# Halves of x and y, uc ahead of the last channel tiles, another order of ff1 and ff2, and new places in SBUF

## What was changed

The first two x tiles are loaded and made in halves; `x_make` of one half now finishes (high part, low part) before the next half begins, on VectorE and ScalarE. `x_square` 0 moves behind `split` 1, `x_square` 1 and 2 behind the `x_make` of tiles 2 and 3, and the `x_make` of tiles 2 and 3 behind the `drain` of value tiles 0 and 1. The product uc goes ahead of the halves of the last two channel tiles. y is turned and scaled in two halves, and the ub products follow these halves. In the MLP, ff2[0] and ff2[1] stand between parts of ff1. Several tensors get other places in SBUF: one weight place at 176 comes free with the gate gb, in place of one at 104 that came free with `y_products` 3; `tok` has one buffer instead of two. The last weight piece is loaded in two halves.

```diff
-    then(("x_make", 0), ("split", 0), ("x_square", 0), ("x_make", 1), ("v_half", (v[0], 0)), ("x_square", 1),
-         ("v_half", (v[1], 0)), ("split", 1), ("x_make", 2), ("v_half", (v[0], 1)), ("x_sum", 0), ("drain", v[0]),
-         ("x_square", 2), ("x_make", 3), ("v_half", (v[1], 1)), ("x_sum", 1), ("drain", v[1]), ("x_square", 3),
+    then(("x_make", (0, 0)), ("split", 0), ("x_make", (1, 0)), ("v_half", (v[0], 0)), ("x_make", (0, 1)),
+         ("v_half", (v[1], 0)), ("x_make", (1, 1)), ("split", 1), ("x_square", 0), ("v_half", (v[0], 1)), ("x_sum", 0),
+         ("drain", v[0]), ("x_make", (2, 0)), ("x_make", (2, 1)), ("x_square", 1), ("v_half", (v[1], 1)), ("x_sum", 1),
+         ("drain", v[1]), ("x_make", (3, 0)), ("x_make", (3, 1)), ("x_square", 2), ("x_square", 3),
...
+    own(uc, 0)
+    own(uc, 1)
+    drain(uc)
     then(("x_half", (xs[6], 0)), ("x_turn", 5), ("x_half", (xs[7], 0)), ("x_half", (xs[6], 1)), ("drain", xs[6]),
          ("conv", xs[6]), ("silu", 8), ("x_half", (xs[7], 1)), ("drain", xs[7]))
-    own(uc, 0, ("x_turn", 6), ("conv", xs[7]), ("silu", 9), ("y_products", 2))
-    own(uc, 1, ("x_turn", 7), ("y_sum", 0))
-    own(ua, 0, ("y_products", 3), ("y_sum", 1), ("drain", uc), ("y_turn", 0), ("y_norm", 0))
-    own(ua, 1)
-    drain(ua)
-    used = rows("w_out", W_ROW["ub"], 0, (0, 1, 2, 3))
+    own(ua, 0, ("x_turn", 6), ("conv", xs[7]), ("silu", 9), ("y_sum", 0))
+    own(ua, 1, ("y_products", 2))
+    drain(ua, ("x_turn", 7), ("y_turn", 0))
+    used = rows("w_out", W_ROW["ub"], 0, (0, 2, 1, 3))
     ub = [tile("ub", j, used) for j in range(2)]
     used = rows("w_merge", 0, 0, (0, 2, 1, 3))
     merge = [tile("merge", j, used) for j in range(2)]
-    own(ub[0], 0)
+    own(ub[0], 0, ("y_products", 3), ("y_sum", 1), ("y_norm", 0))
+    own(ub[1], 0, ("y_turn", 1))
     own(ub[0], 1)
     drain(ub[0])
-    own(ub[1], 0, ("m_turn", 0))
-    own(ub[1], 1)
+    own(ub[1], 1, ("m_turn", 0))
...
+    ff1 = [pair("ff1", i, "w_ff1", 0, D * i, (0, 2, 1, 3)) for i in range(2)]
+    early = rows("w_ff1", 0, 2 * D, (0, 1))
     ff2 = [pair("ff2", 0, "w_ff2", 0, 0)]
-    for i in range(1, 3):
-        ff1.append(pair("ff1", i + 1, "w_ff1", 0, D * (i + 1)))
-        ff2.append(pair("ff2", i, "w_ff2", D * i, 0))
-    ff2.append(pair("ff2", 3, "w_ff2", 3 * D, 0))
+    ff1.append(tile("ff1", 2, early + rows("w_ff1", 0, 2 * D, (2, 3))))
+    ff2.append(pair("ff2", 1, "w_ff2", D, 0))
+    ff1.append(pair("ff1", 3, "w_ff1", 0, 3 * D))
+    ff2 += [pair("ff2", i, "w_ff2", D * i, 0) for i in range(2, 4)]
     own(ff1[0], 0, ("h2", 1))
     own(ff1[1], 0)
     own(ff1[0], 1)
     drain(ff1[0])
     own(ff1[1], 1, ("f_turn", 0))
     drain(ff1[1])
-    own(ff2[0], 0, ("f_turn", 1), ("r2", 0))
-    own(ff2[0], 1)
-    for i in range(2, 4):
-        own(ff1[i], 0)
-        own(ff1[i], 1)
-        drain(ff1[i])
-        own(ff2[i - 1], 0, ("f_turn", i))
-        own(ff2[i - 1], 1)
+    own(ff1[2], 0, ("f_turn", 1))
+    own(ff2[0], 0)
+    own(ff2[0], 1, ("r2", 0))
+    own(ff1[2], 1)
+    drain(ff1[2])
+    own(ff2[1], 0, ("f_turn", 2))
+    own(ff2[1], 1)
+    own(ff1[3], 0)
+    own(ff1[3], 1)
+    drain(ff1[3])
+    own(ff2[2], 0, ("f_turn", 3))
+    own(ff2[2], 1)
     own(ff2[3], 0)
...
-             "pv": main_before(("swa_pv", 0)) - 1, "cb": main_before(("cb", 0)) - 1, "state": main_before(("y_products", 3)) - 1}
+             "pv": main_before(("swa_pv", 0)) - 1, "cb": main_before(("cb", 0)) - 1,
+             "own": CLOSED[tile_of("gb")]}
 RAW_AT = [(0, "start", None), (8, "start", None), (16, "start", None), (24, "start", None), (32, "start", None),
           (56, "start", None), (128, "start", BEFORE_SB - 1), (136, "start", BEFORE_SB - 1),
-          (186, "start", UC_BEGUN - 1), (96, "dt", B_MADE - 1), (104, "dt", B_MADE - 1),
+          (192, "start", Y_BEGUN - 1), (96, "dt", B_MADE - 1), (104, "dt", B_MADE - 1),
           (112, "scored", None), (136, "summed", None), (120, "attention", None), (128, "attention", None),
-          (148, "bias", None), (157.5, "pv", None), (166, "cb", None),
+          (148, "bias", None), (157.5, "pv", None), (166, "cb", None), (176, "own", None),
           (48, "split", None), (40, "window", None), (64, "window_half", None), (72, "window", None),
-          (80, "window_half", None), (88, "window", None), (104, "state", None)]
+          (80, "window_half", None), (88, "window", None)]
...
-        tok = [at("tok%d" % i, a, [T]) for i, a in enumerate((144, 146))]
-        wrow = at("wrow", 176, [512])
-        x_own = at("x_own", 174, [512])
+        tok = at("tok", 144, [T])
+        wrow = at("wrow", 106, [512])
+        x_own = at("x_own", 104, [512])
...
-        gates = [at("gates%d" % b, 178 + 2 * b, [512]) for b in range(3)]
-        zs = at("zs", 184, [512])
-        yout = at("yout", 184, [512])
-        y = at("y", 186, [512])
-        y_sq = at("y_sq", 188, [512])
-        merged = at("merged", 190, [512])
-        ub = at("ub", 192, [512])
-        hown = at("hown", 194, [KT, OWN])
-        oc = at("oc", 196, [PAIRS, OWN])
-        oa = at("oa", 197, [PAIRS, OWN])
+        gates = [at("gates%d" % b, 184 + 2 * b, [512]) for b in range(3)]
+        zs = at("zs", 190, [512])
+        yout = at("yout", 190, [512])
+        y = at("y", 192, [512])
+        y_sq = at("y_sq", 194, [512])
+        merged = at("merged", 146, [512])
+        ub = at("ub", 198, [512])
+        hown = at("hown", 178, [KT, OWN])
+        oc = at("oc", 200, [PAIRS, OWN])
+        oa = at("oa", 201, [PAIRS, OWN])
         yT = at("yT", 144, [4, 2, OWN])
-        mT = at("mT", 146, [4, 2, OWN])
-        h2T = at("h2T", 184, [4, 2, OWN])
-        fr = [at("fr%d" % i, 188 + 4 * i, [512]) for i in range(2)]
+        mT = at("mT", 192, [4, 2, OWN])
+        h2T = at("h2T", 190, [4, 2, OWN])
+        fr = [at("fr%d" % i, 194 + 4 * i, [512]) for i in range(2)]
...
-                if n < 2:
-                    sy.dma_start(raw[s][:, 0:HALF], ins["weights"][n, :, 0:HALF]).then_inc(half_in[n], 16)
+                if n < 2 or n == len(PIECES) - 1:
+                    sy.dma_start(raw[s][:, 0:HALF], ins["weights"][n, :, 0:HALF]).then_inc(
+                        half_in[n] if n < 2 else last_half_in, 16)
...
-            load_x(0)
+            load_x_half(0, 0, x_lower_in[0])
             load_piece(0)
-            load_x(1)
+            load_x_half(1, 0, x_lower_in[1])
+            load_x_half(0, 1, x_in[0])
+            load_x_half(1, 1, x_in[1])
             load_piece(1)
             load_x(2)
...
                 elif kind == "x_make":
-                    for half in range(2):
-                        feats = slice(4 * half, 4 * half + 4)
-                        a.wait_ge(h_made, 2 * k + half + 1)
-                        a.activation(hH[:, feats, P * k:P * k + P], hf[:, k, feats, :], ACT.Copy).then_inc(h_hi, 1)
+                    t, half = k
+                    feats = slice(4 * half, 4 * half + 4)
+                    a.wait_ge(h_made, X_MAKES.index(k) + 1)
+                    a.activation(hH[:, feats, P * t:P * t + P], hf[:, t, feats, :], ACT.Copy).then_inc(h_hi, 1)
...
                 elif kind == "x_make":
-                    v.wait_ge(x_in[k], 16)
-                    for half in range(2):
-                        feats = slice(4 * half, 4 * half + 4)
-                        w = vec[:, V_MIX + 4 * half:V_MIX + 4 * half + 4].unsqueeze(2).broadcast_to([P, 4, P])
-                        v.tensor_tensor(hf[:, k, feats, :], xin[k][:, feats, :], w, ALU.mult).then_inc(h_made, 1)
-                    for half in range(2):
-                        feats = slice(4 * half, 4 * half + 4)
-                        v.wait_ge(h_hi, 2 * k + half + 1)
-                        v.tensor_tensor(hL[:, feats, P * k:P * k + P], hf[:, k, feats, :],
-                                        hH[:, feats, P * k:P * k + P].bitcast(F32), ALU.subtract).then_inc(h_lo, 1)
+                    t, half = k
+                    feats = slice(4 * half, 4 * half + 4)
+                    w = vec[:, V_MIX + 4 * half:V_MIX + 4 * half + 4].unsqueeze(2).broadcast_to([P, 4, P])
+                    v.wait_ge(x_lower_in[t] if t < 2 and half == 0 else x_in[t], 16)
+                    v.tensor_tensor(hf[:, t, feats, :], xin[t][:, feats, :], w, ALU.mult).then_inc(h_made, 1)
+                    v.wait_ge(h_hi, X_MAKES.index(k) + 1)
+                    v.tensor_tensor(hL[:, feats, P * t:P * t + P], hf[:, t, feats, :],
+                                    hH[:, feats, P * t:P * t + P].bitcast(F32), ALU.subtract).then_inc(h_lo, 1)
...
-                        if ci < 2:
-                            v.wait_ge(*((q_turned, 1) if ci else (dt_product, 2)))
-                        v.tensor_tensor(tok[ci % 2][:, :], BANKS[b], rrow[:, :], ALU.mult).then_inc(bank_read[b], 1)
+                        v.wait_ge(*((conv_sum, ci) if ci else (q_turned, 1)))
```

(108 more changed lines are left out.)

## The program it belongs to

```python
h = rms_norm(x, norm_mix_w)
qa, ka, va, z, xbc, dt_raw, qs, ks_, vs, gate_logits = split_cols(h @ w_in)
oa = swa_sink_attention(qa, ka, va, sinks, rel_bias)
ob = ssd_mixer(z, xbc, dt_raw, conv_w, conv_b, dt_bias, a_log, d_skip, ssd_norm_w)
    # conv + silu on xbc, chunked scan, y * silu(z), a norm over each of two groups of 512 columns
oc = stick_breaking_attention(qs, ks_, vs)
gates = sigmoid(gate_logits)
ua, ub, uc = oa @ wo[:512], ob @ wo[512:1536], oc @ wo[1536:]
x = x + (gates[0] * ua + gates[1] * ub + gates[2] * uc) @ w_merge
h = rms_norm(x, norm_ffn_w)
x = x + square(relu(h @ w_ff1)) @ w_ff2
return rms_norm(x, final_norm_w)      # D_MODEL 1024, D_FF 4096, float32
```

## Where the time went without the edit

| | |
|---|---|
| median of 3 runs | 296.64 us (296.44 to 296.87) |
| profiled execution, its time | 294.74 us |
| its span, slowest core | 293.0 us (cores 289.1 to 293.0) |
| TensorE busy | 261.9 us (89%) |
| VectorE, ScalarE busy | 124.2, 83.8 us |
| HBM read over the span | 81.75 MB, 280 GB/s |
| DMA in 150 to 170, 170 to 180, 180 to 190 us | 354, 81, 290 GB/s |
| DMA in 210 to 280 us | 312 to 362 GB/s |
| TensorE idle ahead of the ff2 products after ff1[1], and of `r2` | 0.69 and 1.29 us |
| TensorE idle ahead of `y_products` 2 and of `y_turn` | 1.2 and 1.4 us |
| TensorE idle in the last stretch, for weights | 3.1 us in four waits |

### One profiled run, no edit

The page is one execution under the profiler, slowest core; times in us unless marked ns, Lnnn a source line. Parts: engine busy times, 40 slices in busy tenths (PEclk is TensorE's granted clock), DMA queues, the critical chain, the costliest instruction groups (busy, mean ns, idle before and its releaser), DMA issues.

```text
span 293.0 us, 3570 instructions; the slowest of 8 cores (289.1 to 293.0 us)
## 1 busy us (share of the span) xinstructions
PE 261.9 (89%) x1439; PEld 158.1 (54%) x1439; DVE 124.2 (42%) x225; ACT 83.8 (29%) x119; POOL 18.7 (6%) x47
## 2 busy tenths in 40 slices
PE   0289999999999999999999999988999988999861
PEld 0268756467557766666858877734553323333220
DVE  0696544144455473363867686367331000000002
ACT  1553343106475644554143321120000010000001
POOL 1000157000010101000000000000000000000000
PEclk9999999999999999999999999999999999999999
DMA  5999944999798734799999936699999999999941
GB/s 111 276 370 327 349 173 140 299 289 329 284 347 254 293 119 174 286 332 305 300 344 344 353 127 245 244 299 315 278 378 309 352 324 353 347 343 339 348 188 37
DMA packets 13104, 82.25 MB, mean 281 GB/s; under 512 B 1528, under 2 KB 2336, under 8 KB 3744
## 3 DMA queue, kind: packets, MB, share of 16 engines
q1 hardware_dynamic: 13008, 81.89, 83.2%
q10 hardware_dynamic: 80, 0.13, 0.1%
HBM read 81.75 MB, written 0.27 MB: 280 GB/s over the span
## 4 chain that ended last, share of the span: by engine, by line
PE 59%; issue 29%; DVE 4%; DMA 3%; ACT 2%; POOL 1%; SPq 0%; POOLq 0%; ACTq 0%
PE pj L1153 26%; PE pj L1141 12%; PE pj L1216 7%; DMA raw<-weights 3%; PE pj L1164 2%; PE mx L1356 1%; PE mx L1365 1%; PE mx L1289 1%; PE mx L1297 1%; PE mx L1302 1%; DVE w_lo L815 1%; DVE xsT L794 1%; PE mx L1315 1%; PE mx L1241 1%; PE mx L1347 1%
## 5 line engine op out<-in xcount | busy, mean ns | idle before, releaser
L1153 PE MATMUL pj<-hH,w_hi 128*128 128x512 f32 x112 | 45.2, 403 | 0.0
L1153 PE MATMUL pj<-hH,w_lo 128*128 128x512 f32 x112 | 43.7, 391 | 0.0
L1153 PE MATMUL pj<-hL,w_hi 128*128 128x512 f32 x112 | 43.7, 390 | 0.0
L1141 PE MATMUL pj<-raw,hown 128*64 128x512 f32 x160 | 36.5, 598 | 0.0
L1141 PE MATMUL mx<-raw,fT 128*64 128x512 f32 x128 | 29.8, 599 | 3.8 <-DMA raw<-weights 3.1
L815 DVE TENSOR_TENSOR w_lo<-raw,w_hi 128x1024 fp32r<-128x1024 f32 x22 | 26.3, 1234 | 12.1 <-ACT w_hi L657 12.1
L1141 PE MATMUL pj<-raw,h2T 128*64 128x512 f32 x128 | 28.2, 593 | 0.6 <-issue 0.6
L794 DVE SCALAR_TENSOR_TENSOR xsT<-tok,cols,xsT 128x509 f32<-128x509 f32 (+2 forms) x30 | 22.5, 749 | 9.2 <-ACT xsT L643 8.5
L1153 PEld LDWEIGHTS pj<-hH,w_hi 128*128 128x128 f32 x112 | 21.0, 188 | 7.6 <-issue 3.6
L1216 PE MATMUL pj<-w_hi,hH 128*128 128x512 f32 x32 | 11.0, 425 | 14.7 <-ACT w_hi L657 12.5
L1153 PEld LDWEIGHTS pj<-hH,w_lo 128*128 128x128 f32 x112 | 21.0, 188 | 4.6
(11 more groups left out here) (251 smaller groups left out, 308.4 us busy)
## 6 DMA issues: line engine op xcount, KB each, us to landing
raw<-weights SPq DMA_DIRECT2D x73, 1024.0 KB, 16.1
xin<-x_window SPq DMA_DIRECT2D x4, 512.0 KB, 11.6
raw<-weights SPq DMA_DIRECT2D x4, 512.0 KB, 11.1
trev<-rel_rows SPq DMA_DIRECT2D x2, 128.0 KB, 12.1
x_own<-x_own SPq DMA_DIRECT2D x2, 128.0 KB, 9.0
wrow<-final_norm_w SPq DMA_DIRECT2D x2, 128.0 KB, 8.9
wdt<-w_dt SPq DMA_DIRECT2D x1, 128.0 KB, 19.3
out<-yout SPq DMA_DIRECT2D x1, 128.0 KB, 2.4
```

Of the source, the lines that this page charges most:

```text
L1141: m = pe.matmul(dst[OWN * h:OWN * h + OWN, first:first + cols.stop - cols.start], tokens(k), w, start=begins, stop=ends)
L1153: m = pe.matmul(dst, w[:, kk, cols], h[:, kk, :], start=kk == 0 and x == 0, stop=kk == KT - 1 and x == 2)
```

## Expected

TensorE was taken as the bound, fed closely by VectorE and ScalarE at the start. The terms +6 +1 -2 -3.1 gave about +1.9, and a little more for late transfers: 298.8 us, range 295.8 to 301.8.

## On the chip

New time over old: 1.048, so slower.

The changed kernel took 312.05 us against 296.75 us before (medians). Without the executions in which the cores of a die ran at a low clock it took 308.98 to 311.76 us, 310.8 on average, against 296.65 before: 1.048 times as long, 95% interval 1.035 to 1.061. The prediction was 298.8 us in a range of 295.8 to 301.8. The profiled execution took 308.98 us, with a span of 307.3 us on its slowest core; before, 294.74 and 293.0.

The account below looks back on a forecast made before the run.

Parts of the forecast that it names:

- The start: Start of the kernel, up to v[2]: TensorE 6 us later, the loss carried on to the y stage.
- the y stage: Around y: old waits of 1.2 and 1.4 us replaced by similar ones, 0 to 2 us worse, +1 in the sum.
- The late weights: Last stretch: TensorE's 3.1 us of waits for weights vanish even against the later TensorE, -3.1 in the sum.
- the transfer gap at 170 to 180 us: Weight transfers: the place at 176 and uc's early end fill this gap, so 3.1 us of waits vanish.
- The chain from the first sum to the second: Start: sum to drain 1.4, drain 0.7, x_make about 3.4 more, square 1.0, adds 1.45, over 7 us.
- The first stall: Start, first x_sum to second: TensorE has one v_half (2.6 us) against the chain, stalling some 4.5 us.
- The second: Start, second sum to third: the same chain runs against two v_halves (5.4 us) and stalls 2 us more.
- The first sum: Start: the first x_sum comes about 0.8 us later, and an old 0.7 us wait for the drain goes.
- The serial form of the halves: Start, x_make: one half in series takes some 2.1 us, 4.2 for a tile where the overlapped form took 2.7.
- The MLP: In the MLP: about 2 us of waits for fT and r2 go away, -2 in the sum.

## Afterwards

### Why the prediction was wrong

**The main cause.** The transfer queue stood still for 15.6 us (8.9 before) on a load that brings no weights. The rows of x and of the final norm go to places that `y_products` 3 reads last. The change moved `y_products` 3 behind the first half of ub, from 200 to 215 us, and left those loads in the middle of the weights, so all weights behind them waited too, though places for five of them were free. When only these loads were issued later, behind 11 instead of 6 of the pieces from 182 us on, the core moved 325 GB/s in 200 to 217 us instead of 119, and TensorE's waits for weights fell from 7.9 us to none. The difference over 17 us is 3.5 MB, some 10 us at the 345 GB/s of the MLP stage. With that one line changed the kernel took 299.7 us instead of 312.05; by the profiled spans, 10.2 of the 14.3 us lost.

How firmly the end hangs on this queue can be read from the traces. From the issue of the row loads to TensorE's last sum it is 87.6 us in the kernel before (200.45 to 288.08) and 87.4 in the changed one (215.00 to 302.35), 88.4 with the start put back (208.18 to 296.60) and 88.0 with the order of the y stage put back (206.36 to 294.34). With the loads issued later it is 77.7 (214.35 to 292.00). So the changed kernel ends 14.3 us later because these loads are issued 14.6 us later: 5.9 of it is the late start, and 8.6 the new order ahead of `y_products` 3, as the run with the order put back shows (215.00 to 206.36). The start and the y stage lose time of their own, but reach the end by way of this queue.

The Trainium skill, "DMA: Bandwidth & Descriptors", section "Anatomy of one DMA — SWDGE (gpsimd) path", says that DMA engines don't wait on semaphores, and that such a wait is made by the sequencer that issues, ahead of dispatch. The trace agrees, for loads that SyncE issues: its row has the wait of 15.6 us, and no weights are issued until the row loads are out (217.5 us).

**The late weights: wrong, and the step that failed.** The prediction's sum was 6 us for the start, 1 for the y stage, -2 for the waits for fT and r2 and -3.1 for the late weights, +1.9 in all; the span grew by 14.3. Of the 12.4 us between them, 8.2 lie behind the first merge product, where -5.1 was expected and +3.1 came, and 4.2 in the stages ahead of it. The prediction said that the place at 176 and the early end of uc fill the transfer gap at 170 to 180 us, and that the 3.1 us of waits for weights therefore vanish. The gap there was indeed filled (81 GB/s before, 343 after), but another opened after 200 us, and the waits grew to 7.9 us (6.9 and 1.0). The changed kernel in these two stretches, its last column GB/s:

```profile
170.00:180.00 10.00, 10.00 (x65) 8.13 (x64) 8.02 (x11) 3.43 (x5) 0.00 (x0) 1.00 0.99 343
210.00:220.00 10.00, 8.93 (x72) 5.94 (x70) 2.29 (x8) 0.72 (x2) 0.73 (x1) 0.78 0.19 46
```

The prediction followed which places come free and never asked what else the queue waits for between two weights, though the diff moved that very product. The kernel before shows the same wait, 8.9 us long.

**The start: right in total, by luck in part.** Expected 6 us later, measured 5.9 (the one-hot product at 50.47 instead of 44.59 us); with the start put back alone the kernel took 302.97 us. The cause is the one that was named: the second sum of squares stands behind the drain and behind `x_make` of tile 2. Moving the squares and the first half of `x_make` ahead of the drain, halves kept, gave 5.6 us (299.7 to 294.06, both with the row loads later). The chain from the first sum to the second was put at over 7 us and took 7.4 (23.30 to 30.70), though its terms as listed add up to 8: the square of 1.0 us ran beside `x_make`. The first stall was put at 4.5 us and measured 4.16. The second, put at 2, never came: TensorE ran at half clock after the first stall (0.51 granted in 30 to 37 us), and its two half tiles took 8.3 us instead of the 5.6 they take at full clock. The next sum was ready at 38.2 us, and TensorE would have been there at 36.7 at full clock, so the low clock, which the prediction did not have, hid a stall of some 1.5 us and stood in the total for it. The first sum came 0.6 us sooner than before, not 0.8 later. The serial form of the halves was priced at 1.5 us for each tile; with the order mended, the one-hot product comes 1.3 us later than with the whole start as before (44.93 against 43.63).

**The y stage: undersized.** Expected 0 to 2 us, measured 5.3 up to the first merge product, and 6.2 when this order alone is undone. The wait ahead of the first ub product is 2.42 us, since VectorE's two operations of the drain of ua (0.68 and 0.69 us) stand ahead of x_turn 7 and of the scaling of y. Behind it half clock costs 2.6 us: the ub product takes 3.68 us instead of 1.95, and the y products 1.90 instead of 1.04. With the row loads later, putting the drain behind them cut the wait to 1.10 us and kept the clock at 1.00, and the kernel took 298.0 instead of 299.7 us.

**The MLP: right, and hidden.** The waits for fT and for r2 (0.69 and 1.29 us) are gone. With the weights in time and the start put back, the stretch from the first product on h2T to the last sum takes 60.7 us instead of 66.9, 6.2 us less, somewhat more than the 5.1 that were expected of those two and of the weights. With start and row loads mended together the change is a gain: 292.57 us, 0.992 of the kernel before. The forecast's direction was right, but only in part for its own reason: with the start put back the kernel was still slower than before (1.027), by the queue that the prediction did not look at.

### What to carry to other kernels

When a change moves a product later, look up every load that waits for it, and what stands behind that load in the same queue: a small load with a late condition holds up every large one behind it, though their places are free. Place such a load just ahead of the first weights that can't be issued before it anyway, and check that it still lands in time: with the drain moved as well, `x_own` landed late by a little here. And when steps are moved forward for one consumer, follow the short chains (sum, scale, drain) that share its engines, and add what a stall of several microseconds costs once more in a lower clock behind it.

### What the runs showed of the hardware

A wait of TensorE of 4.16 us was followed by some 5 us at half clock, 1.2 of 2.4 GHz (PEclk in 30 to 37 us, the third number from the end):

```profile
30.00:37.00 7.00, 6.30 (x16) 5.05 (x17) 3.60 (x8) 2.78 (x4) 0.93 (x1) 0.51 1.00 353
```

In the y stage waits of 0.9 and 2.4 us, with a few short products between them, were followed by half clock as well, and with 0.9 and 1.1 us they were not. The price at the start was 2.7 us beyond the stall (8.3 against 5.6 us for 24 products), so that the stall of 4.2 us and the low clock came to 6.8. The Trainium skill, "TensorE: Matmul & The Clock Gate", section "What's actually happening", says that there are two states, half rate for an array that has been idle and full rate for a busy one; the trace agrees, with pairs of products at 1.05 or 0.61 us and hardly anything between.

The profile's granted clock does not show this at the very start. In the kernel before, pairs took 1.06 us from 12.5 to 15.2 us and 0.62 behind that, though PEclk reads 1.00 there. The changed kernel's first product came 1.7 us sooner (10.83 instead of 12.53), but its pairs took 1.06 us for some 5.2 us instead of 2.7, so that its first sum came only 0.6 us sooner.

Late weights cost more than the waits show. In the last part eight products of 512 columns take 1.94 us between two waits and 1.75 us within a run of 48 (10.52 / 6): each wait costs about 0.2 us more than its row says, some 1.5 us over eight waits. This was worked out from the rows of two runs and not tried by itself.

The two loads of `x_own` landed in 3.2 us behind the idle queue, and in 10.3 us when they were issued at the same time behind five more weight pieces. Both were early enough, since `x_own` is first used at 229.4 and 228.8 us. With the drain of ua moved too they took 13.4 us, and VectorE waited for them.
